# Shares of a unit for the norm, LayerNorm, query and mixing steps of a two-layer trunk, and pooling tiles one unit ahead

**Profiler page.** One profiled execution on the slowest core, in us unless ns is written; L12 is line 12 of the kernel. 1 busy time (PEld: TensorE's weight loads), 2 busy tenths in 40 slices (PEclk: granted clock), 3 DMA queues, 4 the chain that ended last, 5 costly groups with the idle time before them and its releaser, 6 DMA issues.

```text
span 1396.8 us, 23838 instructions; the slowest of 8 cores (1391.8 to 1396.8 us)
## 1 busy us (share of the span) xinstructions
PE 1286.6 (92%) x8312; PEld 724.2 (52%) x8312; DVE 689.2 (49%) x1171; ACT 552.2 (40%) x1015; POOL 68.8 (5%) x101
## 2 busy tenths in 40 slices
PE   2789997769999999999999988989999999999996
PEld 1446655335555555555555554555555555555553
DVE  1246643645555544443445556557444444444666
ACT  2463477777543311111112688886111111113344
POOL 1000000022020000000000000000000000000000
PEclk9899998689999999999999999999999999999998
DMA  9995773860002307568430031235050402200222
GB/s 194 241 163 85 134 131 57 148 121 1 1 1 38 54 1 121 92 98 132 79 68 1 1 62 30 35 58 91 9 84 1 69 1 27 42 1 3 43 99 98
DMA packets 51025, 94.86 MB, mean 68 GB/s; under 512 B 20448, under 2 KB 42080, under 8 KB 42976
## 3 DMA queue, kind: packets, MB, share of 16 engines
q0 software_dynamic: 17680, 74.51, 30.9%
q1 hardware_dynamic: 33232, 18.83, 5.8%
HBM read 144.11 MB, written 8.39 MB: 109 GB/s over the span
## 4 chain that ended last, share of the span: by engine, by line
PE 75%; DMA 9%; ACT 5%; SPq 4%; issue 3%; DVE 2%; POOL 1%; DVEq 0%; ACTq 0%; POOLq 0%
PE ps L838 21%; PE ps L827 21%; PE ps L853 20%; DMA sb<-adaw 6%; DMA sb<-sb 3%; PE ps L813 3%; SPq L564 2%; PE ps L766 2%; SPq L573 2%; PE ps L785 2%; PE ps L782 2%; PE ps L799 1%; ACT sb L998 1%; PE ps L867 1%; PE ps L739 1%
## 5 line engine op out<-in xcount | busy, mean ns | idle before, releaser
L1218 DVE SCALAR_TENSOR_TENSOR sb<-ps,sb 128x416 f32<-128x416 f32 (+2 forms) x560 | 349.4, 642 | 54.6 <-PE ps L853 20.6
L827 PE MATMUL ps<-sb 128*128 128x416 bf16 (+2 forms) x1760 | 353.5, 342 | 6.4 <-ACT sb L998 6.4
L838 PE MATMUL ps<-sb 128*128 128x416 bf16 (+2 forms) x1760 | 351.3, 341 | 0.0
L1212 DVE TENSOR_TENSOR sb<-ps,sb 128x416 bf16<-128x416 f32 (+2 forms) x220 | 128.9, 586 | 447.3 <-PE ps L838 384.6
L853 PE MATMUL ps<-sb 128*128 128x416 bf16 (+2 forms) x1760 | 346.0, 336 | 1.5 <-DVE sb L1218 0.9
L1030 ACT ACTIVATE sb<-ps 128x416 f32<-128x416 f32 (+2 forms) x220 | 112.0, 509 | 566.4 <-PE ps L827 566.0
L827 PEld LDWEIGHTS ps<-sb 128*128 128x128 bf16 x1760 | 169.2, 97 | 148.5 <-issue 10.1
L838 PEld LDWEIGHTS ps<-sb 128*128 128x128 bf16 x1760 | 168.2, 96 | 143.3 <-issue 1.5
L853 PEld LDWEIGHTS ps<-sb 128*128 128x128 bf16 x1760 | 168.9, 97 | 134.6 <-issue 4.5
L946 ACT ACTIVATE sb<-sb 128x416 bf16<-128x416 f32 (+5 forms) x240 | 120.7, 537 | 95.1 <-DVE sb L1218 38.7
L998 ACT ACTIVATE sb<-sb 128x416 bf16<-128x416 f32 (+2 forms) x120 | 85.6, 729 | 29.2 <-DVE sb L1142 29.0
(11 more groups left out here) (67 smaller groups left out, 696.9 us busy)
## 6 DMA issues: line engine op xcount, KB each, us to landing
sb<-adaw POOLq DMA_DIRECT2D x24, 1024.0 KB, 10.5
sb<-wg POOLq DMA_DIRECT2D x8, 1024.0 KB, 10.1
sb<-wu POOLq DMA_DIRECT2D x8, 1024.0 KB, 17.1
sb<-wd POOLq DMA_DIRECT2D x8, 1024.0 KB, 21.6
sb<-x POOLq DMA_DIRECT2D x4, 1664.0 KB, 57.6
sb<-w POOLq DMA_DIRECT2D x6, 1024.0 KB, 19.6
y<-sb SPq DMA_DIRECT2D x3, 1664.0 KB, 5.4
sb<-sb SPq DMA_DIRECT2D x48, 65.5 KB, 2.8
```

The lines of the kernel that those rows point to most:

```text
L827: m = e.matmul(cols(pair_banks(s)[0], n), ring[slot_of(L, p)][0][:, kc, fi * 128:(fi + 1) * 128], uv(k, j, kc), start=kc == 0, stop=kc == ...
L838: m = e.matmul(cols(pair_banks(s)[1], n), ring[slot_of(L, p)][1][:, kc, fi * 128:(fi + 1) * 128], uv(k, j, kc), start=kc == 0, stop=kc == ...
L1212: e.tensor_tensor(z[:, fi, :n], pair_banks(s)[1][:, :n], SG[PAIR_I[g] % 2][:, :n], ALU.mult).then_inc(dve_z.sem, 1)
L1218: e.scalar_tensor_tensor(xv(k, j, c), cols(bank_of(s), n), gate, xv(k, j, c), ALU.mult, ALU.add).then_inc(dve_x.sem, 1)
```

**Starting point.**

- time, median of 3 (range): 1400.19 us (1399.15 to 1402.46)
- profiled execution, its own time: 1398.58 us
- its span, slowest core: 1396.8 us
- TensorE busy: 1286.6 us (92%)
- VectorE busy: 689.2 us (49%)
- ScalarE busy: 552.2 us (40%)
- granted TensorE clock, mean of the eight cores: 0.965 to 0.971

**Reference program.**

```python
D_MODEL, BATCH, SEQ, DEPTH = 1024, 2, 8192, 2
D_FF, CONV_WIDTH, POOL_WINDOWS, EPS = 2816, 31, (2, 4, 8, 16), 1e-6

def conformer_conv(h, w1, b1, w_dw, b_dw, ln_g, ln_b, w2, b2):
    u = h @ w1 + b1
    a, g = jnp.split(u, 2, axis=-1)
    u = a * jax.nn.sigmoid(g)
    u = causal_depthwise_conv(u, w_dw) + b_dw          # width 31
    u = jax.nn.silu(layer_norm(u, ln_g, ln_b))
    return u @ w2 + b2

def multiscale_pool(h, w_grp, ls):
    # 4 channel groups of 256: trailing mean over 2, 4, 8 or 16 positions, less the token itself
    mixed = (pooled - hf).astype(h.dtype)
    return jnp.einsum("bsgc,gcd->bsgd", mixed, w_grp).reshape(B, S, D) * ls

def swiglu_ffn(h, w_gate, w_up, w_down):
    return (jax.nn.silu(h @ w_gate) * (h @ w_up)) @ w_down

for i in range(DEPTH):                                 # layer 0: convolution, layer 1: pooling
    sh_m, sc_m, g_m, sh_f, sc_f, g_f = jnp.split(silu(c) @ ada_w[i] + ada_b[i], 6, axis=-1)
    h = rms_norm(x, norm_mix_g[i]) * (1 + sc_m) + sh_m
    x = x + (1 + g_m) * (conformer_conv if i == 0 else multiscale_pool)(h, ...)
    h = rms_norm(x, norm_ffn_g[i]) * (1 + sc_f) + sh_f
    x = x + (1 + g_f) * swiglu_ffn(h, ...)
return rms_norm(x, final_g)
```

**Modification.** A table gives the shares of each tile's tracks in place of common ones: `ln`, `a3`, `f0` and `pw2` in the LayerNorm stage, `pm`, `q`, `mix` and `f1` at the join. An entry of three shares is the place of the statistics and root, then lo and hi of the chunks. `late` moves the last modulation block of layer 0 from 0.7 to 0.09 of its step. The list of units at the join becomes explicit: piece 5 of tiles 0, 1 and 2 comes one unit earlier, each changing places with a unit of piece 4; those of tiles 3 and 4 stay. Pooling follows at fixed distances behind a tile's piece 5, so its steps move with it. The weights of the first three pieces of layer 1 are asked for at one place in the list, from which `behind` moves each to just after the product that frees its slot. The matmuls and all other operations are the same.

```diff
--- before.py
+++ after.py
@@ -143,6 +143,18 @@
 
 
 AFTER = 0.25
+PLACE = {
+    "ln": [None, (0, 0.86), (0.3, 0.93), (0.45, 1), (0.54, 1)],
+    "a3": [None, (0.26, 0.77), (0.53, 0.94), (0.58, 1)],
+    "f0": [(0.13, 0.19, 0.4), (0.17, 0.2, 0.76), (0.12, 0.4, 0.68), (0.19, 0.29, 0.45), (0.59, 0.6, 0.88)],
+    "pw2": [(0, 0.95), (0.37, 0.76), (0.19, 1), (0.29, 1), (0.03, 0.77)],
+    "pm": [(0.11, 0.35, 0.81), (0.28, 0.56, 0.93), (0.03, 0.51, 0.95), (0.2, 0.73, 0.88), (0.41, 0.5, 0.8)],
+    "q": [(0.18, 0.34), (0.15, 0.54), (0.15, 0.61), (0.16, 0.37), (0.1, 0.35)],
+    "mix": [(0.7, 0.83), (0.46, 0.85), (0.68, 0.84), (0.4, 1), (0.53, 1)],
+    "f1": [(0.1, 0.23, 0.72), (0.25, 0.31, 0.64), (0.02, 0.25, 0.75), (0.31, 0.32, 0.88), (0.37, 0.48, 0.78)],
+    "late": [0.09],
+}
+SEAM = [(0, 5, 0), (0, 4, 2), (0, 5, 1), (0, 4, 3), (0, 5, 2), (0, 4, 4), (0, 5, 3), (0, 5, 4), (1, 0, 0), (1, 0, 1), (1, 0, 2), (1, 0, 3), (1, 0, 4)]
 RING = [(L, p) for L in (0, 1) for p in range(NP)]
 RING_SLOT = [0, 1, 2, 0, 1, 2, 1, 2, 0, 1, 2, 0]
 WEIGHTS_BEHIND = [(("wt",) + RING[r], ("mix", NTL - 1, NCH - 1) if r == 8 else
@@ -211,14 +223,15 @@
     for k in range(NTL + 3):
         tracks = []
         if 2 <= k < NTL + 2:
-            tracks += [(norm("f0", k - 2)[:2], AFTER, AFTER), (norm("f0", k - 2)[2:], AFTER + 0.1, AFTER + 0.5)]
+            at, lo, hi = PLACE["f0"][k - 2]
+            tracks += [(norm("f0", k - 2)[:2], at, at), (norm("f0", k - 2)[2:], lo, hi)]
         if k < NTL:
-            tracks.append((lnorm(k) if k else first, 0.3 if k > 1 else 0, 0.95))
+            tracks.append((lnorm(k) if k else first,) + (PLACE["ln"][k] if k else (0, 0.95)))
         if 1 <= k < NTL - 1:
-            tracks.append((sq("a3", k + 1), 0.6, 1))
+            tracks.append((sq("a3", k + 1),) + PLACE["a3"][k])
         if k == 2:
             tracks.append(([("wt", 0, 1)], 0.3, 0.3))
-            tracks.append(([("mods", 11), ("ada", 12), ("der", 0, "gf")], 0.7, 0.7))
+            tracks.append(([("mods", 11), ("ada", 12), ("der", 0, "gf")], PLACE["late"][0], PLACE["late"][0]))
         if k == NTL + 1:
             tracks.append(([("wt", 0, 2)], 0, 1))
         pw2 = with_squares([("pw2", k - 1, do) for do in range(NCH)], "f0", k - 1) if 1 <= k <= NTL else []
@@ -226,10 +239,10 @@
         for p in range(2 if k >= 3 else 0):
             u += ffn_unit((0, p, k - 3), before)
             before = (0, p, k - 3)
-        base = weave(u, (pw2, 0.1, 1)) if u else pw2
+        base = weave(u, (pw2,) + PLACE["pw2"][min(k - 1, NTL - 1)]) if u else pw2
         out += weave(base, *tracks) if base else [s for t in tracks for s in t[0]]
     units = [(0, p, j) for p in range(2, NP - 2) for j in TILES]
-    units += [(0, NP - 2, j) for j in range(3)]
+    units += [(0, NP - 2, j) for j in TILES if (0, NP - 2, j) not in SEAM]
     n = 12
     late = {(2, 1): 0.3, (2, 2): 0.95, (2, 4): 0.3, (3, 0): 0.95, (3, 2): 0.3, (3, 3): 0.95}
     for unit in units:
@@ -249,29 +262,26 @@
         elif p == NP - 2 and j == 0:
             out.append(("pool",))
         before = unit
-    units = [(0, NP - 1, 0), (0, NP - 2, 3), (0, NP - 1, 1), (0, NP - 2, 4)] + [(0, NP - 1, j) for j in (2, 3, 4)]
-    units += [(1, 0, j) for j in TILES]
+    units = SEAM
     at = {u[2]: i for i, u in enumerate(units) if u[:2] == (0, NP - 1)}
     for u, unit in enumerate(units):
         steps = ffn_unit(unit, before, "pm" if before[:2] == (0, NP - 1) else None)
         tracks = []
         for j in TILES:
             if u == at[j] + 2:
-                tracks += [(norm("pm", j)[:2], AFTER, AFTER), (norm("pm", j)[2:], 0.55, 1)]
+                at_, lo, hi = PLACE["pm"][j]
+                tracks += [(norm("pm", j)[:2], at_, at_), (norm("pm", j)[2:], lo, hi)]
         for j in TILES:
             if u == at[j] + 3:
                 qs = [("q", j, i, h) for i in range(0 if j else -1, 4) for h in range(2)]
                 mix = with_squares([("mix", j, co) for co in range(NCH)], "f1", j)
-                tracks += [(qs, 0, 0.5), (mix, 0.5, 1)]
+                tracks += [(qs,) + PLACE["q"][j], (mix,) + PLACE["mix"][j]]
             if u == at[j] + 4:
-                tracks += [(norm("f1", j)[:2], AFTER, AFTER), (norm("f1", j)[2:], AFTER + 0.1, AFTER + 0.5)]
+                at_, lo, hi = PLACE["f1"][j]
+                tracks += [(norm("f1", j)[:2], at_, at_), (norm("f1", j)[2:], lo, hi)]
         out += weave(steps, *tracks)
-        if u == 4:
-            out.append(("wt", 1, 0))
-        if u == 7:
-            out.append(("wt", 1, 1))
-        if u == at[NTL - 1] + 3:
-            out.append(("wt", 1, 2))
+        if unit == (0, NP - 1, 2):
+            out += [("wt", 1, 0), ("wt", 1, 1), ("wt", 1, 2)]
         before = unit
     units = [(1, p, j) for p in range(1, NP - 2) for j in TILES]
     units += [(1, p, j) for j in TILES for p in (NP - 2, NP - 1)]
```

**Effect.** Faster: a run takes 1.6% less time than it did.

| | before | after |
|---|---|---|
| time, from the ratio of paired runs | 1401.33 us | 0.9844 (95% interval 0.9805 to 0.9883), so about 1379 us |
| join of the layers: start of the last modulation block to the end of the span | 673.9 us | 660.3 us |
| LayerNorm stretch: start of the first second-pointwise matmul (`pw2`) to the start of modulation block 12 | 272.4 us | 262.6 us |

The two stretches are differences of start times on TensorE's timeline, before as the median of the eight cores, after as that of cores 4 to 7: in the profiled execution of after, as in some executions of most versions, the other die ran at a lower clock, so rows of after are taken from cores 4 to 7 and laid beside the same cores of before.

The account below looks back on a forecast made before the run. Matmul work was taken as fixed, TensorE losing time only to waits or a lower clock. Join about 16 us, LayerNorm stage 0 to 2: 1400.2 less 17, about 1383 us, range 1374 to 1394.

Parts of the forecast that it names:

- The join gives about 16 us, 10 to 17 of TensorE's idle time and 2 to 4 from the clock: Join, 780 to 960 us: 10 to 17 of 20.9 us idle back, mostly query waits for the pooling norm; clock 2 to 4.
- Slack ahead of the queries, and tiles one unit ahead to unload ScalarE: Join: a fifth to a third of a unit between norm and queries, tiles 0 to 2 one unit earlier; about 16 us.
- ScalarE is nearly the limit, so moving tiles ahead helps: Join, 860 to 940 us: ScalarE busy 70.7 of 80 us; moving tiles 0 to 2 ahead starts its work earlier.
- The LayerNorm stage gives 0 to 2 us, whatever the shares: 250 to 320 us, 17.4 us idle: first tiles have too few matmuls beside ScalarE's and VectorE's chain; gain 0 to 2 us.
- The new weights' requests cause no wait: Requests for the new weights stay behind the down products that free their slots; no wait counted for them.
- Mixing squeezed into 0.13 of a unit may only move the waits: Join: TensorE waits for VectorE's updates instead, and the denser LayerNorm order adds 3 us: 1404 us; slower given 0.04.

**Why the prediction was right in the whole and wrong in some of its parts.**

**The cause.** The change saves about 22 us, 1401.33 to about 1379 us (ratio 0.9844, 0.9805 to 0.9883), in two stretches that add up. With the join of the layers changed alone the kernel took 0.9919 of the time before and with the LayerNorm stage alone 0.9925; the product is 0.9844. In these two kernels the stretch from the join to the end falls from 673.9 to 660.5 us, and that of the LayerNorm stage from 272.4 to 262.7, within 0.2 us of the whole change's. Neither gives the other anything. In both it is the same thing: every engine runs its list in order, and steps whose inputs were still being made stood at the head of TensorE's.

**"The join gives about 16 us, 10 to 17 of TensorE's idle time and 2 to 4 from the clock": 13.4 us.** Right in place and in the wait that it named; how the two halves of the change help is the next point. TensorE's idle time from 780 to 960 us fell by 11.5 us (19.9 to 8.4), inside the 10 to 17 forecast, and the waits of the query matmuls for the pooling norm from 16.2 to 7.9 us on core 4. About 2 us of the 13.4 are then left for the clock, an estimate from these two numbers; it rose in the window from 0.95 to 0.97. The new shares leave 0.20 to 0.37 of a unit between norm and queries, for tile 0 a little more than the fifth to a third that was named.

**"Slack ahead of the queries, and tiles one unit ahead to unload ScalarE": right only together.** The prediction told the two as two helps to one gain. With the new shares and the old order of units the join gained 3.3 us; with the new order and the old shares it lost 3.3 us; together they gained 13.4. With the shares alone the queries' waits fell to 4.8 us, but mixing and statistics matmuls then waited for VectorE and ScalarE, 7.5 us in three rows where 8.4 us was all the idle time that the changed kernel has left. With the order alone tile 3's queries waited 6.2 us instead of 1.4. With the old shares its queries still stood right behind their norm, and the new order had taken away the mixing of tile 2, which covered the norm's end before; that this is the reason is read from the order of the steps. That the shares need the order because ScalarE's steps are then spread better over the units is likely, but no run shows it.

**"ScalarE is nearly the limit, so moving tiles ahead helps": not as it was told.** ScalarE's work from 780 to 960 us is 145.8 us before and 145.5 after, so the gain does not come from less work for it in the stretch; and moving the tiles alone did not help, though it took ScalarE's busy time from 860 to 940 us from 70.3 to 60.7 us. In the changed kernel ScalarE is busy 69.1 us of these 80, almost as before, and TensorE's idle time still falls from 13.2 to 2.9 us. So the amount of ScalarE's work was not the limit; the place of its steps was.

**"The LayerNorm stage gives 0 to 2 us, whatever the shares": wrong, it gave 9.8 us.** This is the step that failed. The reason given was that the first tiles have too few matmuls beside the chain of ScalarE and VectorE. For tile 1 this holds in part: its second-pointwise matmuls waited 4.7 us before and 4.2 after (core 4, added up from the timeline). But of the 17.4 us that the slowest core idled, 6.4 were waits of the first gate matmuls (L827), whose inputs were late by the order of the engines that make them and not by their work: with only the place of tile 0's norm changed, these waits were gone. This is ScalarE's timeline before, core 4: L998 makes the norm's chunks of tile 0, which the gate matmuls need; L1004 makes LayerNorm chunks of tile 2, and each waits for VectorE first.

```profile
292.45 0.73 ACT L1004 ACTIVATE sb<-sb 128x416 bf16<-128x416 f32 x1 [1.60 <-DVE sb L1169]
293.09 0.70 ACT L998 ACTIVATE sb<-sb 128x400 bf16<-128x400 f32 x1
...
295.07 0.73 ACT L1004 ACTIVATE sb<-sb 128x416 bf16<-128x416 f32 x1 [0.83 <-DVE sb L1169]
...
296.14 0.70 ACT L998 ACTIVATE sb<-sb 128x400 bf16<-128x400 f32 x1
```

One engine further back, VectorE on the same core: L1142 is the multiplication ahead of each L998, L1169 the one ahead of each L1004, and L1169 waits for GpSimd (L660), which subtracts the mean.

```profile
291.77 0.59 DVE L1169 TENSOR_TENSOR sb<-sb 128x416 f32<-128x416 f32 x1 [1.34 <-POOL sb L660]
292.27 0.57 DVE L1142 TENSOR_TENSOR sb<-sb 128x400 f32<-128x400 f32 x1
294.38 0.59 DVE L1169 TENSOR_TENSOR sb<-sb 128x416 f32<-128x416 f32 x1 [1.54 <-POOL sb L660]
294.89 0.57 DVE L1142 TENSOR_TENSOR sb<-sb 128x400 f32<-128x400 f32 x1
```

So the norm's chunks come singly, between LayerNorm chunks that are 2.6 us apart (292.45 to 295.07 on ScalarE), each held up on its way over GpSimd, VectorE and ScalarE.

And ScalarE after, core 7, where all of the norm's chunks (now L1008) are through before the first of tile 2 (L1014):

```profile
289.47 1.32 ACT L1008 ACTIVATE sb<-sb 128x400 bf16<-128x400 f32 x2
290.95 0.72 ACT L1008 ACTIVATE sb<-sb 128x400 bf16<-128x400 f32 x1 [0.16 <-DVE sb L1152]
...
292.02 0.70 ACT L1008 ACTIVATE sb<-sb 128x400 bf16<-128x400 f32 x1
...
294.36 0.73 ACT L1014 ACTIVATE sb<-sb 128x416 bf16<-128x416 f32 x1 [0.76 <-DVE sb L1179]
```

The Trainium skill, "PSUM — Partial Sum Buffer", section "Engine vs sequencer instructions", calls the queues of ScalarE, VectorE and GpSimd strictly first in, first out; the trace agrees: L1142 stands behind L1169 on VectorE while that waits 1.34 and 1.54 us for GpSimd, and so the L998 behind it on ScalarE comes late. What this did to TensorE is seen on core 7, first before (L827 gate, L838 up matmuls), then after (L837, L848):

```profile
294.32 0.85 PE L827 MATMUL ps<-sb 128*128 128x400 bf16 x4
296.24 0.33 PE L827 MATMUL ps<-sb 128*128 128x400 bf16 x1 [1.06 <-ACT sb L998]
299.29 0.49 PE L827 MATMUL ps<-sb 128*128 128x400 bf16 x1 [2.72 <-ACT sb L998]
301.46 0.49 PE L827 MATMUL ps<-sb 128*128 128x400 bf16 x1 [1.68 <-ACT sb L998]
302.75 0.49 PE L827 MATMUL ps<-sb 128*128 128x400 bf16 x1 [0.79 <-ACT sb L998]
303.04 2.87 PE L838 MATMUL ps<-sb 128*128 128x400 bf16 x8
305.70 1.18 PE L813 MATMUL ps<-sb 128*128 128x416 bf16 x5
```

```profile
293.63 1.55 PE L837 MATMUL ps<-sb 128*128 128x400 bf16 x8
295.02 1.55 PE L848 MATMUL ps<-sb 128*128 128x400 bf16 x8
```

The same 16 matmuls take 11.4 us before (294.32 to 305.70) and 2.8 after. Of the difference 6.2 us are waits; the up matmuls right behind them also run at about half the pace, eight in 2.87 us instead of 1.55. The early place of tile 0's norm by itself gained only 3.7 us, since tile 2's second-pointwise matmuls, next in the list, then waited longer for their own LayerNorm chunks (5.1 instead of 2.6 us). With 16 more ready matmuls of tile 0 ahead of these, and a modulation block early in its step, it was 6.8 us of the stage's 9.8; by the timeline about 1.3 us of that come ahead of the filling, but the two were not run apart. The last 3 us come with the other shares of the stage; which, stays open.

**"The new weights' requests cause no wait": right.** On core 4 no matmul from the join to the end waits for a transfer in the changed kernel. With these requests moved and nothing else of the join changed, the stretch to the end took 674.3 us, before 673.9.

**"Mixing squeezed into 0.13 of a unit may only move the waits": did not come about.** The changed kernel shows no wait of a mixing matmul in the join. The share of 0.13 is that of tile 0 alone; the other tiles have 0.16 to 0.60 of a unit, where it was 0.5. It did come about in part with the new shares in the old order of units, where mixing matmuls waited 3.4 us for VectorE's updates. (The 1404 us given for this way were summed wrongly: 1400 and 3 are 1403.)

**The sum.** 17 us were forecast and about 22 came, within the range; the join was put 2.6 us too high and the LayerNorm stage 8 to 10 us too low. The two stretches give about 23 us; some cores lose a little of it between them (last section). The misses cancel in part, and that is luck: the total is a worse witness for the reasoning than its parts.

**What to carry to other kernels.**

Where a page shows matmuls waiting in a row for single chunks, look at the timelines of the engines that make them before blaming their load: if other work stands between the chunks and itself waits, a new order can give time back without less work. Take away one such wait together with ready work for what comes next in the list, since the next step may be short of its own inputs (here 3.7 us alone, 6.8 us with filling and an early modulation block). And try changes of order in combination: here the new shares of the join gained 3.3 us, its new order of units lost 3.3, and both gained 13.4.

**What the runs showed of the hardware.**

A chain of single waits cost TensorE more than its idle time. In the busy-time view of core 7 before, the granted clock is 0.50, which is 1.2 of 2.4 GHz, in the 2.8 us right behind the gate matmuls' waits (first line the waits, second line behind them):

```profile
core 7: us, PE busy (x) PEld busy (x) DVE busy (x) ACT busy (x) POOL busy (x), PEclk, DMA share, GB/s
294.50:303.00 8.50, 2.25 (x8) 0.70 (x7) 4.41 (x11) 6.52 (x11) 3.78 (x5) 0.77 0.48 89
303.00:305.80 2.80, 2.80 (x10) 1.26 (x9) 0.98 (x3) 2.42 (x5) 2.46 (x3) 0.50 0.96 193
```

How much such a stretch costs depended on what stood in it. The modulation block of 32 one-column matmuls took 0.94 us at full clock before, and 1.04 us at a granted clock of 0.50 after, where the change had put it right behind a chain of waits (both core 7; the last line is the busy-time view of core 7 after, columns as above):

```profile
288.78 0.94 PE L739 MATMUL ps<-sb 128*128 128x1 bf16 x32
```

```profile
275.55 1.04 PE L749 MATMUL ps<-sb 128*128 128x1 bf16 x32
```

```profile
275.50:276.50 1.00, 1.00 (x34) 0.99 (x34) 0.63 (x1) 0.98 (x4) 0.00 (x0) 0.50 0.00 0
```

Matmuls of 400 columns took nearly double (2.87 instead of 1.55 us for eight), these only a tenth more. The Trainium skill, "TensorE: Matmul & The Clock Gate", section "Wait — 56ns, not 53.3ns?", gives a floor of about 25 ns from start to start however few the columns; the trace agrees: at full clock the next matmul starts 0.80 us after the block's first, which is 25 ns for each of the 32, and 0.90 us or 28 ns at 0.50.

Some cores needed 2 to 6 us more between the first and the last modulation block of layer 1 (195 to 199 against 193 us). This shows on some cores of the changed kernel, of the one with the join changed alone, of the one with only its order of units, and of the two with only one or three entries of the LayerNorm stage, so it does not come from one part of the change; it does not show in the kernel before, nor with the whole LayerNorm stage changed alone. On eleven such cores modulation matmuls waited 1.4 to 4.1 us for their weights' transfer (3.3 us on core 4 of the changed kernel); before, those of the slowest core waited 0.5 us. Why these transfers come late is open.
